# A gated recurrence on one core: score blocks one key tile later, scaled queries behind the sum, latent norm ahead of the rotated keys' low part

**Trace summary.** One profiled execution on the slowest core, in us unless ns is written; L12 is line 12 of the kernel. 1 busy time (PEld: TensorE's weight loads), 2 busy tenths in 40 slices (PEclk: granted clock), 3 DMA queues, 4 the chain that ended last, 5 costly groups with the idle time before them and its releaser, 6 DMA issues.

```text
span 1284.5 us, 16123 instructions
## 1 busy us (share of the span) xinstructions
PE 1272.7 (99%) x6217; PEld 1063.7 (83%) x6217; DVE 751.1 (58%) x1361; ACT 692.7 (54%) x1047; POOL 498.1 (39%) x207
## 2 busy tenths in 40 slices
PE   9999999999999999999999999999999999999998
PEld 7888888888887888888888888888888888888886
DVE  6656556552138356565668388888757556642442
ACT  5535544542235657666447578878655545462422
POOL 4453433434444332322345633343433333234530
PEclk9999999999999999999999999999999999999999
DMA  5732232324333232332143322222223222326411
GB/s 183 268 122 94 90 98 87 98 92 164 96 102 98 76 107 78 97 98 65 58 157 112 115 82 67 81 72 78 83 82 101 84 78 75 96 94 206 163 58 66
DMA packets 42588, 132.30 MB, mean 103 GB/s; under 512 B 6992, under 2 KB 9744, under 8 KB 42000
## 3 DMA queue, kind: packets, MB, share of 16 engines
q1 hardware_dynamic: 36416, 115.36, 28.5%
q10 hardware_dynamic: 6096, 15.92, 3.5%
HBM read 124.97 MB, written 10.49 MB: 105 GB/s over the span
## 4 chain that ended last, share of the span: by engine, by line
PE 83%; DVE 8%; ACT 6%; issue 2%; DMA 1%; POOL 0%; SPq 0%; ACTq 0%; DVEq 0%
PE banks L516 25%; PE banks L518 25%; PE banks L517 25%; PE banks L723 2%; PE banks L715 1%; PE banks L704 1%; ACT whi L1113 1%; DVE hd L2017 1%; DVE ylo L1783 1%; PE banks L630 1%; DMA raw<-w 1%; DVE hs L1984 1%; PE banks L965 1%; DVE nfull L1779 1%; ACT L1403 0%
## 5 line engine op out<-in xcount | busy, mean ns | idle before, releaser
L506 POOL TENSOR_TENSOR wlo<-raw,whi 128x1024 fp32r<-128x1024 f32 (+2 forms) x198 | 487.1, 2462 | 714.4 <-ACT whi L1113 714.2
L516 PE MATMUL banks<-hhi,whi 128*128 128x512 f32 x736 | 293.6, 399 | 0.2 <-DVE hlo L1830 0.2
L518 PE MATMUL banks<-hlo,whi 128*128 128x512 f32 x736 | 287.4, 390 | 0.0
L517 PE MATMUL banks<-hhi,wlo 128*128 128x512 f32 x736 | 287.1, 390 | 0.0
L1113 ACT ACTIVATE whi<-raw 128x1024 fp32r<-128x1024 f32 (+2 forms) x198 | 205.3, 1037 | 144.3 <-PE banks L518 77.7
L516 PE MATMUL banks<-yhi,whi 128*128 128x512 f32 x432 | 170.6, 395 | 0.2 <-DVE ylo L1783 0.2
L518 PE MATMUL banks<-ylo,whi 128*128 128x512 f32 x432 | 168.3, 390 | 0.0
L517 PE MATMUL banks<-yhi,wlo 128*128 128x512 f32 x432 | 168.2, 389 | 0.0
L518 PEld LDWEIGHTS banks<-hlo,whi 128*128 128x128 f32 x736 | 138.2, 188 | 30.0
L516 PEld LDWEIGHTS banks<-hhi,whi 128*128 128x128 f32 x736 | 138.3, 188 | 26.0 <-DVE hlo L1830 1.0
L517 PEld LDWEIGHTS banks<-hhi,wlo 128*128 128x128 f32 x736 | 138.6, 188 | 24.7
(11 more groups left out here) (407 smaller groups left out, 2258.6 us busy)
## 6 DMA issues: line engine op xcount, KB each, us to landing
raw<-w SPq DMA_DIRECT2D x193, 512.0 KB, 3.6
rel_tab<-relx ACTq DMA_DIRECT2D x1, 4096.0 KB, 20.1
tab<-rel_tab SPq DMA_DIRECT2D x16, 224.0 KB, 3.5
x<-xt ACTq DMA_DIRECT2D x1, 2048.0 KB, 9.3
x_kept<-x ACTq DMA_DIRECT2D x1, 2048.0 KB, 7.3
parts_kept<-mcg SPq DMA_DIRECT2D x8, 256.0 KB, 4.4
mgt<-parts_kept SPq DMA_DIRECT2D x8, 256.0 KB, 3.9
x<-x_kept ACTq DMA_DIRECT2D x1, 2048.0 KB, 10.5
```

The lines of the kernel that those rows point to most:

```text
L506: nc.gpsimd.tensor_tensor(lo[:, begin:width], raw[:, n % 2, begin:width], f32(hi[:, begin:width]), ALU.subtract).then_inc(lo_done, 1)
L516: nc.tensor.matmul(dst, a[0], b[0], start=first, stop=False)
L517: nc.tensor.matmul(dst, a[1], b[0], start=False, stop=False)
L518: return nc.tensor.matmul(dst, a[0], b[1], start=False, stop=last)
```

**Old kernel.**

| what | value |
|---|---|
| median of three runs | 1286.68 us |
| the profiled execution | 1286.33 us |
| its span, first to last instruction | 1284.5 us |
| busy: TensorE, weight load | 99%, 83% |
| busy: VectorE, ScalarE, GpSimd | 58%, 54%, 39% |
| granted TensorE clock, mean | 0.999 |
| DMA, mean over the span | 103 GB/s |
| chain that ended last: TensorE's share | 83% |

**Reference program.**

```python
b = jnp.cumsum(log_f, axis=3)                       # within a chunk
q_in = q * jnp.exp(b); k_in = k * jnp.exp(-b)
k_out = k * jnp.exp(b_last - b)
scores = where(causal, einsum('nbhtk,nbhsk->nbhts', q_in, k_in), 0.0)
o_intra = einsum('nbhts,nbhsv->nbhtv', scores, v)
def step(state, inp):
    o_inter = einsum('bhtk,bhkv->bhtv', q_n, state)
    state = state * dec_n[..., None] + einsum('bhsk,bhsv->bhkv', k_n, v_n)
...
q = rms_norm_2(cq, q_a_g) @ w_uq                    # latent attention
kv = rms_norm_2(ckv, kv_a_g) @ w_ukv
k_pe = apply_rope(kr, cos, sin)
```

**Patch.** Three moves; no instruction is added or removed. TensorE: the score blocks that stood behind key tiles 5, 6 and 7 stand behind 6 and 7. VectorE and ScalarE: `hqb` is made behind the low parts and the sum of the head before, and its high part `hqbs` comes, from the second round on, behind the next round's low outputs and weight copy, in a function of its own, `hg_scaled`. Latent norm: `mkp`'s copy and its low part stand behind the latents.

```diff
@@ TensorE, hg_scores
-                if k == 5:
+                if k == 6:
                     pe.wait_ge(hpV.sem, hpV.at("qlo", s))
...
                     hg_block(s, 1)
                     hg_block(s, 3, slice(CROSS, CROSS + P))
-                if k == 6:
+                if k == 7:
                     if s >= 1:
                         pe.wait_ge(hoV.sem, hoV.at("sum", s - 1))
                     hg_block(s, 0)
-                if k == 7:
                     hg_block(s, 3, slice(0, CROSS))
@@ ScalarE, hg_halves
                 nc.scalar.activation(hqxs[0][:, :, HC:HX], hqx[:, :, HC:], ACT.Copy).then_inc(hpA.did("qhi"), 1)
+
+            def hg_scaled(r):
                 act.wait_ge(hpV.sem, hpV.at("qb", r))
                 nc.scalar.activation(hqbs[:, r % 2, :, 0, :], hqb[:, :, :], ACT.Copy).then_inc(hpA.did("qbhi"), 1)
@@ ScalarE, the rounds
                 if u >= 0:
                     hg_low(u)
-                cut()
+                    cut()
+                    hg_scaled(s)
+                else:
+                    cut()
                 if s >= 0:
                     hg_silu_z(s)
...
                     hg_halves(0)
+                    hg_scaled(0)
                     cut()
@@ ScalarE, latent norm
             cut()
-            act.wait_ge(dnV.sem, dnV.at("sum"))
-            nc.scalar.activation(mkp[:, 0, :], mt1[:, 0, :], ACT.Copy).then_inc(dnA.did("kp"), 1)
             act.wait_ge(dnP.sem, dnP.at("wide"))
...
                 nc.scalar.activation(lhi[:, t, :], dsq[:, t, :], ACT.Copy).then_inc(dnA.did(f"hi{t}"), 1)
+            act.wait_ge(dnV.sem, dnV.at("sum"))
+            nc.scalar.activation(mkp[:, 0, :], mt1[:, 0, :], ACT.Copy).then_inc(dnA.did("kp"), 1)
             cut()
@@ VectorE, hg_project
                                 ALU.mult).then_inc(hpV.did("kb"), 1)
-                V.tensor_tensor(hqb[:, :, :].rearrange("p b (c i) -> p b c i", i=HC), qin[:, 1:TT],
-                                spread(hfac[:, 1:TT, 0:4].unsqueeze(3), (TT - 1, HB, HC)),
-                                ALU.mult).then_inc(hpV.did("qb"), 1)
                 dve.wait_ge(hpA.sem, hpA.at("qehi", r))
...
                 if r >= 1:
                     hg_sum(r - 1)
+                V.tensor_tensor(hqb[:, :, :].rearrange("p b (c i) -> p b c i", i=HC), qin[:, 1:TT],
+                                spread(hfac[:, 1:TT, 0:4].unsqueeze(3), (TT - 1, HB, HC)),
+                                ALU.mult).then_inc(hpV.did("qb"), 1)
                 dve.wait_ge(hpA.sem, hpA.at("qbhi", r))
@@ VectorE, latent norm
             turned_sum(dnV)
-            dve.wait_ge(dnA.sem, dnA.at("kp"))
-            V.tensor_tensor(mkp[:, 1, :], mt1[:, 0, :], f32(mkp[:, 0, :]), ALU.subtract).then_inc(dnV.did("kplo"), 1)
             gains = cols("qa_g", QL) + cols("kva_g", KL)
...
+            dve.wait_ge(dnA.sem, dnA.at("kp"))
+            V.tensor_tensor(mkp[:, 1, :], mt1[:, 0, :], f32(mkp[:, 0, :]), ALU.subtract).then_inc(dnV.did("kplo"), 1)
             part0(0)
```

More of the change, by code:

```diff
@@ L377, in build @@
         hpV = steps("hp_dve", ["k", "b", "rest", "t12", "t03", "pairs", "mid", "three0", "three1", "four", "qin", "qend",
-                               "kout", "two", "three", "kb", "qb", "qelo", "kolo", "qlo", "qblo"], HH)
+                               "kout", "two", "three", "kb", "qelo", "kolo", "qlo", "qb", "qblo"], HH)
         htP = steps("ht_pe", ["kt", "scores", "u", "o"], HH)
@@ L387, in build @@
         dnP = steps("dn_pe", ["tok", "wide"])
-        dnA = steps("dn_act", numbered("sq", QL + KL) + ["root", "kp", "wide0", "wide1"] + numbered("hi", QL + KL))
-        dnV = steps("dn_dve", ["q1", "q2", "k1"] + ["mean", "inv", "turn", "cross0", "cross1", "diag", "cross2", "cross3", "sum", "kplo"]
+        dnA = steps("dn_act", numbered("sq", QL + KL) + ["root", "wide0", "wide1"] + numbered("hi", QL + KL) + ["kp"])
+        dnV = steps("dn_dve", ["q1", "q2", "k1"] + ["mean", "inv", "turn", "cross0", "cross1", "diag", "cross2", "cross3", "sum"]
                     + ["full0"] + [name for t in range(1, QL + KL) for name in (f"full{t}", f"lo{t - 1}")]
-                    + [f"lo{QL + KL - 1}"])
+                    + [f"lo{QL + KL - 1}", "kplo"])
         mpP = steps("mp_pe", ["q"], MH)
```

**After the run.** Slower: a run takes 1.5% more time than it did.

The changed kernel takes **1305.82 us** in the median of four runs (1304.94 to 1306.63); the kernel before took 1286.72 beside it. The ratio is **1.0148** (95% interval 1.0132 to 1.0164): slower by 19.1 us, where 18.4 were forecast. The profiled execution took 1305.47 us, with a span of 1303.7.

A forecast was written before the change was run, and what follows sets the result against it. A ring through ScalarE and VectorE was taken to set the 28.00 us round; +19.30 for seven rounds and -0.86 for the latent norm gave +18.44 on 1286.33, and 0.35 for the median: 1305.1 us, range 1302 to 1310.

The forecast's parts named there:

- The bound: Recurrence rounds: a ring through ScalarE and VectorE, not TensorE's own time, sets the round at 28.00 us.
- Blocks one key tile later, counted at nothing: TensorE's score blocks: the wait for `hqxlo` goes, but a later wait on TensorE covers the gain, so nothing counted.
- `hqb` held until 0.41 behind GpSimd: VectorE: moved `hqb` ends 0.41 us behind GpSimd's subtraction, making ScalarE's table load 2.85 us later, the ring 30.85 us.
- The case in which the weight copy doesn't start earlier: Upper bound: GpSimd's subtraction keeps its time, `hqb` ends at 804.65; 3.47 us per round, +22.8, 1309.5 us.
- Seven rounds less 0.65 of slack, +19.30: Recurrence: 7 x 2.85 = 19.95 us, less once the 0.65 us the last score block had to spare.
- Latent norm, -0.86: Latent stage: TensorE's two waits for `llo` go, winning 0.22 + 0.30 of idle and 0.17 for each.
- The sum: Whole kernel: 19.30 - 0.86 = +18.44 us.
- Rival 1: VectorE's `hqb` passes GpSimd unheld: load 1.26 us later per round, +7.3, 1294.0 us; chance 0.11.
- Rival 2: ScalarE's idle 1.77 us ahead of `hss` swallows its lateness; not slower, 1281.6 us; chance 0.05.
- each wait for `mzg`: TensorE's last score block in seven rounds: longest waits, released by ScalarE's `mzg`, 3 us and more each.
- the 3.6 us: TensorE at the last score block: about 3.6 us of start-to-start loss per round, waiting for `mzg`.
- the price at 2.2: TensorE's slow matmuls after a longer idle: 2.2 us, counting only in the last round; then 1307 in the central case.

The follow-up runs named there:

- GpSimd made to wait: The changed kernel, with GpSimd's subtraction that runs beside `hqb` waiting until `hqb` is done, in the same seven rounds: 1293.88 us, ratio 1.005.
- `hqb` put back: The changed kernel with `hqb` back ahead of the low parts on VectorE, `hqbs` still behind the weight copy on ScalarE: 1284.06 us, ratio 0.9974.
- the high half out of the ring: The changed kernel with `hqbs` behind the second weight copy, its low half behind the scores' low part on VectorE: 1281.24 us, ratio 0.9953.

**Why the prediction was right.**

- **The bound.** Right: the ring through ScalarE and VectorE sets the round, not TensorE's wait. The blocks alone left 28.00 as it was, and the other periods follow the table load. From the start of `hqxhi` to the load 2.97 us pass before, 5.80 in the change, 4.21 with GpSimd made to wait, 2.77 with `hqb` put back, and 2.35 with the high half out of the ring. Subtracted from the periods (28.00, 30.84, 29.24, 27.80, 27.39) that leaves 25.03 or 25.04 each time.
- **Blocks one key tile later, counted at nothing.** Right, in the whole change and alone. TensorE's own round, put at 27.25, is 27.13.
- **`hqb` held until 0.41 behind GpSimd.** Right to the hundredth (809.88 and 810.29), and with it the load 2.85 us later: 2.83 measured from `hqxhi`, and 30.84 as the period. The case in which the weight copy doesn't start earlier did not arise.
- **Seven rounds less 0.65 of slack, +19.30.** Measured 19.19.
- **Latent norm, -0.86.** Measured -0.67 from the last block to the end, in two parts. At the two places of the earlier trace rows no wait is left; the same two matmuls after are 0.69 us apart instead of 1.27:

```profile
988.58 0.39 PE L516 MATMUL banks<-lhi,whi 128*128 128x512 f32 x1
...
989.27 0.40 PE L516 MATMUL banks<-lhi,whi 128*128 128x512 f32 x1
```

  Both places together give 1.06, since the matmul behind each wait had come 0.10 late as well. But 0.40 is lost again at a later latent matmul, at 1012.87, which starts 0.54 behind the one ahead of it and 0.06 behind the end of VectorE's `mcg` (1012.81). Further up in VectorE's list stands another held instruction, which ends just behind a subtraction of GpSimd:

```profile
1006.97 1.38 DVE L2207 TENSOR_SCALAR msm<-msm 128x4 f32<-128x4 f32 x1
1005.94 2.39 POOL L506 TENSOR_TENSOR wlo<-raw,whi 128x1024 fp32r<-128x1024 f32 x1 [2.70 <-ACT whi L1112]
```

  In the six other kernels with the latent part it takes 0.52 to 0.90 us, `mcg` comes in time, and the stretch from the last block to the end is 1.04 to 1.17 shorter than before. That this hold costs the 0.40 is read from the trace, and no run tests it. So the term itself was somewhat small.
- **The sum.** +18.44 against 19.14: 0.62 more at the kernel's start, 0.11 less in the recurrence, 0.19 more in the latent norm's stretch. The largest piece is not the change's, and that the sum came out so near owes a little to pieces of either sign.
- **Rival 1** (`hqb` passes GpSimd, 29.26 per round, 1294.0): it didn't happen, but GpSimd made to wait gave what it would have given, 29.24 and 1293.88. **Rival 2** (the ring has slack): refuted, ScalarE's idle time ahead of `hss` swallowed nothing: it is 1.77 us as before.
- **A size that was off.** I had said that each wait for `mzg` would be 3 us and more. They are 1.75 to 2.92, a mean of 2.2. The remainder of the 3.6 us is not won: in two rounds some 0.5 us of it pass at the key transposes, and in the others TensorE's own work had grown, as the last section shows.

**What to carry to other kernels.**

Before moving an instruction off an engine that seems late, find the ring that fixes the period (the same product in two rounds, divided by the rounds) and ask which instruction of it will stand behind the moved one; a wait saved on the busiest engine was worth nothing here while the ring stayed as it was. A VectorE instruction that grew fourfold beside GpSimd's work was harmless where VectorE would have idled next, and cost its growth, 1.60 us a round, as soon as an instruction of the ring on another engine waited for it. The better move was to take the consumer out of the ring, not to move the producer.

**What was not expected of the hardware.**

TensorE's clock falls behind some of the new waits. The table by windows of the changed kernel, 3.4 us from the last block on in each of the seven rounds (columns: window, its length, busy time and instructions of PE, PEld, DVE, ACT and POOL, then the granted clock, DMA share, GB/s):

```profile
751.60:755.00 3.40, 3.36 (x9) 2.83 (x10) 2.20 (x6) 2.46 (x4) 0.83 (x1) 0.53 0.02 5
782.50:785.90 3.40, 3.40 (x9) 2.94 (x10) 2.26 (x6) 2.40 (x4) 0.89 (x1) 0.50 0.00 0
813.30:816.70 3.40, 3.39 (x16) 2.89 (x17) 2.23 (x6) 2.44 (x4) 0.85 (x1) 1.00 0.01 2
844.20:847.60 3.40, 3.40 (x10) 2.86 (x11) 2.27 (x7) 2.39 (x4) 0.90 (x1) 0.53 0.00 0
875.00:878.40 3.40, 3.39 (x16) 2.89 (x17) 2.23 (x6) 2.44 (x4) 0.85 (x1) 1.00 0.00 0
905.80:909.20 3.40, 3.36 (x10) 2.90 (x11) 2.20 (x6) 2.46 (x4) 0.83 (x1) 0.56 0.00 0
936.70:940.10 3.40, 3.40 (x16) 2.90 (x17) 2.26 (x6) 2.40 (x4) 0.89 (x1) 1.00 0.00 0
```

In the first, second, fourth and sixth rounds 9 or 10 matmuls start instead of 16, and the granted clock is 0.50 to 0.56: nearly all of the stretch at 1.2 GHz instead of 2.4. The idle times ahead of these were 1.75, 1.88, 2.92 and 2.89 us; ahead of the other three 1.84, 1.97 and 2.10. The length of the wait alone does not sort them. The matmuls of the fourth:

```profile
844.17 0.63 PE L516 MATMUL banks<-hqxhi,hkohi 128*128 128x320 f32 x1 [2.92 <-ACT mzg L1368]
...
845.13 0.63 PE L516 MATMUL banks<-hhi,whi 128*128 128x512 f32 x1
845.56 0.63 PE L517 MATMUL banks<-hhi,wlo 128*128 128x512 f32 x1
```

The slab's matmuls start 0.43 us apart instead of 0.23. This time is lost on TensorE and not to the kernel: the next round's last block still comes 30.84 us later, and its wait is shorter by as much. That is why the third wait is 1.84 and the fourth, with no slow stretch ahead of it, 2.92. All seven waits have a successor in the ring but the last, and behind that the clock stayed at 1.00 in this execution. The mean granted clock of the other executions of the changed kernel was 0.991 to 0.995, against 0.999 before, so they had slow stretches too.

What such a stretch costs behind the last wait shows in the kernel with the queries' part only. The same table and two of its matmuls:

```profile
936.80:940.20 3.40, 3.35 (x11) 2.80 (x12) 2.19 (x6) 2.46 (x4) 0.83 (x1) 0.66 0.00 0
938.30 0.63 PE L516 MATMUL banks<-hhi,whi 128*128 128x512 f32 x1
938.73 0.63 PE L517 MATMUL banks<-hhi,wlo 128*128 128x512 f32 x1
```

Its last wait was 1.90 us of idle time, and eight matmuls behind it started some 0.43 us apart. Against the same matmuls of the changed kernel that cost 1.6 us, and no later round took it up; I had put the price at 2.2. In that kernel a wait of 2.47 us was followed by a clock of 1.00, so there too the length alone sorts nothing.
